# First attentions: transposes and weighings ahead of the half dense unit in each step

## What was changed

Within a step, TensorE's half unit moves from behind the scores (and the head sum) to the end, behind the turn and the weighing. Nothing changes on the other engines.

```diff
                     pe.matmul(bank(6), ones[:], tmp[h][:], start=True, stop=True).then_inc(head_mm, 1)
-                un, part = half_at(g)
-                if un:
-                    half(un, part, hH, hL)
                 if 0 <= g - 2 < AB:
                     turn_ab(g - 2)
                 m = g - 2
@@
                 if m > A_ITEMS and (m - A_ITEMS) % 8 == 0:
                     weigh_b((m - A_ITEMS) // 8 - 1)
+                un, part = half_at(g)
+                if un:
+                    half(un, part, hH, hL)
```

## The computation

```python
z = h @ w_in[layer]                       # (1, 512, 1024) @ (1024, 5120)
# a: differential attention, 4 heads, 2 maps of width 64, values of width 128
sc = jnp.einsum('bqhcd,bkhd->bchqk', qi, k) * scale
sc = jnp.where(mask[None, None, None], sc, NEG)
p = jax.nn.softmax(sc, axis=-1)
attn = p[:, 0] - lam * p[:, 1]
o = jnp.einsum('bhqk,bkhd->bqhd', attn, v)
# b: band attention, 8 heads of width 64, with a relative bias
sc = jnp.einsum('bqhd,bkhd->bhqk', qi, kb) * scale + bias[None]
p = jax.nn.softmax(sc, axis=-1)
o = jnp.einsum('bhqk,bkhd->bqhd', p, vb)
```

## Baseline

| what | value |
|---|---|
| time, median of 3 (lowest to highest) | 1591.3 us (1590.6 to 1591.68) |
| the profiled execution's own time | 1591.37 us |
| its span | 1589.5 us |
| granted TensorE clock, mean | 0.997 |
| TensorE busy over the span | 1570.1 us (99%) |
| VectorE, ScalarE, GpSimd busy | 851.3 (54%), 603.8 (38%), 643.8 us (41%) |
| chain that ended last, by engine | PE 95%, ACT 2%, DVE 2%, issue 1% |
| TensorE busy from 150 to 182 us, and from 290 to 300 us | 32.00 of 32.00, 10.00 of 10.00 us |
| matmuls of the half units (`half`, L1221), 3 groups of 288 | 119.3 + 113.0 + 112.7 us |
| mean of one such matmul | 414, 392, 391 ns |

### One profiled run, no edit

One profiled execution on the slowest core, in us unless ns is written; L12 is line 12 of the kernel. 1 busy time (PEld: TensorE's weight loads), 2 busy tenths in 40 slices (PEclk: granted clock), 3 DMA queues, 4 the chain that ended last, 5 costly groups with the idle time before them and its releaser, 6 DMA issues.

```text
span 1589.5 us, 19680 instructions
## 1 busy us (share of the span) xinstructions
PE 1570.1 (99%) x7788; PEld 1255.6 (79%) x7788; DVE 851.3 (54%) x1283; ACT 603.8 (38%) x965; POOL 643.8 (41%) x289
## 2 busy tenths in 40 slices
PE   8999999999999999999999999999999999999997
PEld 6876767788887788777877788888888888888886
DVE  3447585675224556552235755477687772534424
ACT  5624443664333532222222344653234321222222
POOL 3533223354831444343443343344235444444441
PEclk9999999999999999999999999999999999999999
DMA  5532121243541268872333234222243333333331
GB/s 167 173 93 67 54 67 54 80 127 99 172 133 40 80 199 285 272 251 82 112 102 106 76 103 139 76 66 55 67 146 107 92 94 93 102 97 93 101 99 53
DMA packets 268990, 177.75 MB, mean 112 GB/s; under 512 B 8329, under 2 KB 247083, under 8 KB 268644
## 3 DMA queue, kind: packets, MB, share of 16 engines
q1 hardware_dynamic: 254860, 147.20, 31.2%
q10 hardware_dynamic: 13480, 27.18, 5.0%
q0 software_dynamic: 560, 2.12, 0.4%
HBM read 171.72 MB, written 4.76 MB: 111 GB/s over the span
## 4 chain that ended last, share of the span: by engine, by line
PE 95%; ACT 2%; DVE 2%; issue 1%; DMA 0%; ACTq 0%; SPq 0%; DVEq 0%
PE ps L1209 57%; PE ps L1221 13%; PE ps L1235 7%; PE ps L1370 3%; PE ps L1375 2%; PE ps L1384 2%; PE ps L1541 1%; PE ps L1434 1%; PE ps L1522 1%; PE ps L1408 1%; PE ps L1420 1%; PE ps L1304 1%; PE ps L1457 1%; PE ps L1443 1%; PE ps L1608 0%
## 5 line engine op out<-in xcount | busy, mean ns | idle before, releaser
L629 POOL TENSOR_TENSOR WL<-raw,WH 128x1024 fp32r<-128x1024 f32 (+2 forms) x272 | 629.6, 2317 | 918.2 <-ACT WH L666 918.0
L666 ACT ACTIVATE WH<-raw 128x1024 fp32r<-128x1024 f32 (+2 forms) x272 | 275.9, 1015 | 733.2 <-PE ps L1209 545.0
L1209 PE MATMUL ps<-hH,WH 128*128 128x512 f32 x688 | 171.5, 391 | 0.0
L1209 PE MATMUL ps<-hL,WH 128*128 128x512 f32 x688 | 170.0, 389 | 0.0
L1209 PE MATMUL ps<-hH,WL 128*128 128x512 f32 x688 | 169.9, 389 | 0.0
L1209 PEld LDWEIGHTS ps<-hH,WH 128*128 128x128 f32 x688 | 128.2, 188 | 30.2 <-issue 4.0
L1209 PEld LDWEIGHTS ps<-hL,WH 128*128 128x128 f32 x688 | 129.1, 188 | 27.0
L1209 PEld LDWEIGHTS ps<-hH,WL 128*128 128x128 f32 x688 | 129.1, 188 | 26.8
L1221 PE MATMUL ps<-hH,WH 128*128 128x512 f32 x288 | 119.3, 414 | 0.1
L1221 PE MATMUL ps<-hH,WL 128*128 128x512 f32 x288 | 113.0, 392 | 0.0
L1221 PE MATMUL ps<-hL,WH 128*128 128x512 f32 x288 | 112.7, 391 | 0.0
(11 more groups left out here) (548 smaller groups left out, 2719.6 us busy)
## 6 DMA issues: line engine op xcount, KB each, us to landing
raw<-in_w_in_dram SPq DMA_DIRECT2D x64, 512.0 KB, 3.6
raw<-in_w_mlp_dram SPq DMA_DIRECT2D x64, 512.0 KB, 3.9
raw<-in_w_gate_up_dram SPq DMA_DIRECT2D x44, 512.0 KB, 3.8
ada_w<-in_w_ada_dram ACTq DMA_DIRECT2D x40, 512.0 KB, 5.2
raw<-in_w_out_dram SPq DMA_DIRECT2D x16, 512.0 KB, 4.0
raw<-in_w_ckv_dram SPq DMA_DIRECT2D x16, 512.0 KB, 3.9
raw<-in_w_down_dram SPq DMA_DIRECT2D x16, 448.0 KB, 3.7
raw<-in_w_cq_dram SPq DMA_DIRECT2D x8, 512.0 KB, 4.3
```

The source lines that it names most:

```text
L629: pool.tensor_tensor(WL[un.slot][:, 0:s_.kt, 0:n], raw[un.slot][:, 0:s_.kt, 0:n], WH[un.slot][:, 0:s_.kt, 0:n].bitcast(F32), ALU.subtract) ...
L666: act.activation(WH[un.slot][:, 0:s_.kt, 0:n], raw[un.slot][:, 0:s_.kt, 0:n], ACT.Copy).then_inc(high_done, 1)
L1209: ins = pe.matmul(dst, w[un.slot][:, q, 0:m], a[:, q, :], start=(k == 0), stop=(k == 3 * kt - 1))
```

## Timing with the edit

Run time went up by 1.6%.

The changed kernel took 1616.65 us (median of 4 runs, 1615.71 to 1618.22) against 1591.13 us of the kernel before on the same chip: a ratio of 1.0161, 95% interval 1.0148 to 1.0173, or 25.5 us more. The profiled execution of it has a span of 1616.3 us; its granted TensorE clock is 0.996 of full speed, against 0.997 before. The clock is no main part of the answer: the two runs at 0.998 took 1615.71 and 1615.97 us, the two at 0.996 1617.33 and 1618.22 us.

What follows compares the result with a forecast made beforehand. TensorE was taken to bound the changed stretch; 12 us lost in b and 7 us in a, with normalising at 0 to 2 and the tail at nothing, made about 19, taken as 18: 1609 us, 80% range 1600 to 1617.

Steps and rivals of the forecast that it cites:

- TensorE bounds the stage, so a wait comes out whole: Changed stretch: TensorE busy 50.00 of 50.00 us, so an added wait lengthens the time almost whole; no wait to remove.
- A wait behind each second half, because ScalarE's copy stands behind the weights: 22 second halves followed by a turn: 0.7 to 0.9 us lost each, some 1.7 without scores; b 12 us, a 7.
- The 0.8 us for the other places in b: Attention b: about 11 second halves with scores behind them, each losing 0.8 us as scores fill only part of the wait.
- In a, the exponentials of a wide item would make the weights start late: Attention a, 7 places: late exponentials of wide items delay ScalarE's weights, about 1 us lost each, 7 us.
- VectorE's normalising has less slack, 0 to 2 us: Changed stage: VectorE's normalising of items has less slack after the change, priced at 0 to 2 us.
- The last step, from about 19 down to 18 us: Sum of the losses lowered from about 19 to 18 us, because copy and scores overlap better in narrow items.
- No gain at the tail: Tail of the changed stage: nothing is won, as TensorE does not wait there.
- The other side of the forecast: ScalarE and VectorE run ahead, waits hide in TensorE's issue gaps: about 1589 us; faster given 0.02, within 0.2% 0.04.

## Review

### Why the prediction was right, and where it missed

**The main cause.** The change took 25.5 us (1591.13 to 1616.65 us), and TensorE waits for 25.9 us in the changed stage, where it had not waited at all. The transposes of an item used to come a half unit (12 matmuls of 512 columns) after the point at which ScalarE could start on a later unit's weights. Now they come right behind the scores. They write PSUM bank 7, which ScalarE must first have emptied of the item before; and in ScalarE's order that copy stands behind the preparation of weights, which waits for the last matmul of a unit's second half and then takes 1.06 us. 20 waits of this kind make 20.6 us, 19 of them of transposes and one of the last weighing of b. With ScalarE's copy put ahead of the weights in the changed kernel, and nothing else altered, the time fell from 1616.65 to 1601.67 us; the same edit on the kernel before left it the same (1591.4 us against 1590.7, ratio 1.0007, interval 0.9997 to 1.0016). With 3 of the 12 matmuls put back ahead of the transposes the kernel took 1601.42 us, with 6 of them 1594.53 us.

**TensorE bounds the stage, so a wait comes out whole.** Right: 25.9 us of waits in an execution that took 26.9 us more than the profiled one before, and 25.5 us between the medians.

**A wait behind each second half, because ScalarE's copy stands behind the weights.** The mechanism was forecast as it turned out, and so, nearly, was the number of places: 20 with a loss and two with nearly none were forecast; 19 transposes and one weighing were found waiting. The forecast price was 12 us in attention b and 7 us in attention a, 19 us together; the transposes' waits are 12.2 and 7.1 us, and the weighing adds 1.3 us, 20.6 us in all. Where the next step has no scores, 1.7 us were forecast and 1.78 measured. The 0.8 us for the other places in b was an average of unlike ones: behind scores of 384 columns (0.88 us) the wait is 0.66 us, but scores of 128 columns take only 0.45 us and leave more. The prediction took scores to fill 0.9 to 1.1 us everywhere, from one row of the widest.

**In a, the exponentials of a wide item would make the weights start late.** This step failed, and that its 7 us came out at 7.1 us was luck. In a widest item's step the exponentials were done at 156.45 us, and ScalarE then idled for 2.43 us until the second half ended, its work on the weights starting at 158.89. What makes the waits of a about 1 us long (0.98 or 1.19 us for five of the seven) is that the scores of the next step are short: the steps behind a second half in a are items of 128 or 384 keys, whose scores take 0.45 or 0.88 us.

**VectorE's normalising has less slack, 0 to 2 us.** Mis-sized: the waits for VectorE took 4.2 us in the changed kernel. 3.4 us of it is normalising. The last 0.8 us is the first score matmul of b, which needs an operand that VectorE scales out of a second half's bank; that half now ends right ahead of the scores, and the prediction had no term for it. And this step holds more than 4.2 us, because the waits for ScalarE hide part of it: with ScalarE's copy put first, the waits for normalising grew from 3.4 to 7.9 us. Some 0.6 us of the growth is that this edit itself starts ScalarE's work on the weights later at two places. The growth of 4.5 us is most of the 5.6 us by which the time, 1601.67 us, stayed above the 1596 us that taking away 20.6 us would give; the other 1.1 us is not explained.

**Nothing was forecast for the weighing of b.** It cost 2.3 us in the changed kernel. Two waits of 0.53 us arise as ScalarE's copy of the next item waits for the weighing, and the next transpose for the copy. The third, of 1.26 us, is the last weighing's own: it waits for a copy that stands behind the weights. With the weighing moved ahead alone and the transposes left in place, the kernel took 1593.62 us against 1590.7; with the transposes moved alone, 1611.45 us. The change's loss is thus mostly the transposes'.

**The last step, from about 19 down to 18 us** for a better overlap in the narrow items, went the wrong way: narrow scores overlap less, not more. From the 18 us forecast to the 25.9 us of waits it is 1.0 us for this, 0.3 us for the transposes behind second halves, 2.3 us for the weighing, and 4.2 us for VectorE. The forecast of 1609 us was 7.7 us low, and 1616.65 us lies just inside its range of 1600 to 1617.

**No gain at the tail.** Right: TensorE ran through there before, so an earlier last weighing had nothing to shorten; that it would lose 1.26 us there was not foreseen. The other side of the forecast, a time of about 1589 us if ScalarE and VectorE ran ahead, did not come about: they can't run ahead of a signal that TensorE gives only at the end of a step.

### What to carry to other kernels

When an operation moves forward on the engine that bounds the kernel, look at each thing it waits for, and ask what stands ahead of the releasing instruction in that engine's own order, and what this in turn waits for: here a copy of 0.26 to 0.6 us, whose input was ready long before, was held by an unrelated instruction that waits for the end of the very work that had been moved behind it. Price the wait at each place with the rows of that place, not with one typical row, since the filling work here runs from nothing to 1.09 us. And expect a second wait under the first: here the removal of the waits for ScalarE's weights, 20.6 us in the trace, gave back 15.0 us, and a growth of 4.5 us in the waits for normalising is most of the difference.

### What the runs showed of the hardware

Some VectorE operations, down to one on two columns, ended only when GpSimd was done. In the kernel with the copy first, a `TENSOR_SCALAR` of 2 columns took 1.83 us (148.18 to 150.01), where the same line takes 0.17 us in the median; GpSimd's subtraction, in both kernels some 2.4 us long, ended at 149.99. The changed kernel shows the same ahead of its longest wait for VectorE:

```profile
237.02 2.35 POOL L629 TENSOR_TENSOR WL<-raw,WH 128x1024 fp32r<-128x1024 f32 x1 [5.22 <-ACT WH L666]
...
237.59 0.15 DVE L2097 TENSOR_SCALAR tiny<-tiny 128x1 f32<-128x1 f32 x1
...
238.26 0.15 DVE L2109 RECIPROCAL tiny<-tiny 128x1 f32<-128x1 f32 x1
...
238.45 1.14 DVE L2111 TENSOR_SCALAR pB<-pB,tiny 128x384 f32<-128x384 f32 x1
...
239.64 0.55 PE L1434 MATMUL ps<-ident,pB 128*128 128x128 f32 x3 [1.45 <-DVE pB L2111]
```

GpSimd ends at 239.37 and VectorE's operation at 239.59; one of its form took 0.42 us elsewhere. Not every small operation is held: the `TENSOR_SCALAR` of one column and the reciprocal that ran while GpSimd was at work took 0.15 us each, and all 32 of that one-column form took 0.153 to 0.155 us. The Trainium skill, in "SBUF — State Buffer", section "Who interferes with whom", states that VectorE and GpSimd share a pair of SBUF ports as an exclusive lock, that a `tensor_scalar` from SBUF to SBUF can take that pair, and that the one that comes second is blocked until the first has finished. These rows agree with it: GpSimd had started first, 0.59 and 1.43 us ahead, and VectorE ended within 0.02 and 0.22 us of it. In the kernel with the copy first, each of the 12 waits for normalising has such a long `TENSOR_SCALAR` (1.14 to 2.30 us) ahead of it in VectorE's order. But the hold need not be the whole of a wait: in the rows above it can account for 0.72 us (1.14 against 0.42) of the 1.45 us. The normalising also stands behind the maxima of the item just scored and the scaling out of a bank, 0.69 and 0.68 us from 236.86 us on, and this step has no half unit. How much of the waits the hold makes is argued and not shown, as no run took GpSimd's work away. It existed in the kernel before as well, with a `TENSOR_SCALAR` of two columns of up to 2.18 us, where TensorE waited for nothing in this stage.
